# End of the expert part reordered: last up weights in contraction halves, sample tile scattered behind the second down half, final product on three engines

## The chip, the cores and the metric

One core of a Trainium2 chip runs the whole kernel, in float32. The metric is the device time of one execution in microseconds; the median of the runs shown counts. Names of engines: TensorE (PE, its weight loads PEld), VectorE (DVE), ScalarE (ACT), GpSimd (POOL) and SyncE (SP), which issues nearly all DMAs.

## What is computed

One step of a decoder with one layer, for a prompt of 256 tokens and 8 sample tokens, width 1024. The first two thirds of the time go to the mixer (retention and RWKV-7). The change lies in the second part, a mixture of 32 experts (each 1024 to 256 to 1024), of which each token uses two, and in the norm behind it:

```python
def _hier_moe(x, p):
    ...
    h = (jax.nn.silu(jnp.einsum('td,edf->tef', xf, p['expert_w_gate']))
         * jnp.einsum('td,edf->tef', xf, p['expert_w_up']))
    h = h * combine[..., None].astype(h.dtype)
    y = jnp.einsum('tef,efd->td', h, p['expert_w_down'])
    return y.reshape(B, L, D).astype(x.dtype)

def _rmsnorm(x, g):
    xf = x.astype(F32)
    y = xf * lax.rsqrt(jnp.mean(xf * xf, axis=-1, keepdims=True) + RMS_EPS)
    return (y * g.astype(F32)).astype(x.dtype)

x = x + _hier_moe(_rmsnorm(x, p['norm_ffn']), p)
return _rmsnorm(x, norm_final), ...
```

## The kernel before

The 264 tokens lie in three tiles of rows: tile 0 and tile 1 with 128 prompt tokens each, tile 2 with the 8 samples. The residual `x`, the normed input `xn` and the row statistics `stat` stay in SBUF for the whole kernel. The experts run in eight quads of four (`QE` = 4, `NQ` = 8). Each expert has room for 32 tokens (`CAP`), so a quad fills 128 slots; where an expert has more tokens, the whole part is run again as a further round (one round here).

Each quad has three stages: gate, up, down. The weights of one expert and one stage are a piece of 1 MB; a piece lies in SBUF as 128 rows of 8 KB. There are 96 pieces, and a ring of 19 places that SP fills in order (`load_round`, line 1644): ahead of each load SP waits until the stage that used the place before is done (`stage_done`). The four down pieces of the last quad (`LAST` = 92 and on) come as eight halves by output columns (`half_in`, line 1639, rows of 2 KB): first all four left halves, then all four right ones (`last_in`). Behind these SP loads the gain of the final norm into a freed place of the ring (`gfin`, line 1669, when `last_quad` is set), and sends the three output tiles, samples first (`ORDER` = (2, 0, 1), line 1673), each when `y_final` says so.

TensorE runs a written order (`one_round`, line 1808). For quad q: gate product (`gate_up`, line 1761, matmuls at 1770, eight contraction steps of four experts), scatter of the quad before (`scatter`, line 1799: six matmuls of 128 slots by 512 columns that spread the slots' results over the tokens; each needs one of two PSUM banks, so it goes in step with VectorE's adds at line 1987), up product (line 1770 as well), slot weights and gather of the next quad (1753, 1742), turn of the hidden values (1778), down product by column halves (`down`, line 1781, matmuls at 1793). Ahead of each stage `landed` (line 1756) waits for the four pieces. ScalarE copies the left half of the down result to `ysb` (line 1870, `y_copy0`), VectorE the right half (line 2019, `y_copy1`).

The last quad has no next one to hide behind. There `last_scatter` (line 1825) follows each down half at once, for tile 2, 0 and 1, into banks of its own (`end_bank`): left down half, wait for `y_copy0`, three scatters, right down half, wait for `y_copy1`, three scatters. VectorE adds each to `x` (`last_add`, matmul to add at line 1993), ScalarE squares and sums each (line 1880) and makes the root (line 1884 behind the right half; line 1886 keeps the sum of the left one). Last, VectorE takes for each tile the reciprocal (line 2027) and one product x * scale * gain over all 1024 columns (line 2029) into `xn`, from where it is sent. GpSimd's block in this part ends early; it only passes on semaphores of early loads (line 1687). Line 191 is the load of a whole piece.

## Time and profile before

| | |
|---|---|
| runs | 792.84 us median of 3 (791.26 to 793.02) |
| profiled execution | 792.34 us, its span 790.8 us |
| mean granted clock of TensorE | 0.966 |
| busy share | PE 90%, PEld 64%, DVE 49%, ACT 23%, POOL 13% |
| DMA at the end | 401 to 421 GB/s in nine fortieths of the span ahead of the last one, 90 GB/s in that |

The page cuts the span into forty stretches of 19.8 us. TensorE is the busiest engine over the whole, but the stretches from 613 us on show the DMA at nine tenths and more, and the last one neither. So the page says only that the end has to be read apart. A busy share of TensorE counts pipelined matmuls and says little of how long it waited; the chain of waits and the timeline of the last 90 us do.

### The profile page before, as it was taken

To read this page: it belongs to the slowest core of one execution; us is meant where nothing else is said; L and a number is where in the kernel's file an instruction comes from. 1 tells how busy PE (TensorE), PEld (TensorE's weight loads), DVE (VectorE), ACT (ScalarE), POOL (GpSimd) and SP (SyncE) were. 2 spreads that over 40 slices of the span, in tenths; PEclk is the share of its full clock that TensorE was granted. 3 is DMA by queue.
4 is the path that set the end of the run, shared out by engine and by line. 5 is a ranking of instruction groups with operands and counts; after the bars stand their busy time and mean duration, and the time that the engine had idled before them with its cause. 6 is when DMAs were issued, how large, how long until landed. Compare 5 with 4: busy or idle time off the path is not lost. (4 is left out here: it accounts for less than half of the span.)

```text
span 790.8 us, 18035 instructions
## 1 busy us (share of the span) xinstructions
PE 715.1 (90%) x7135; PEld 507.4 (64%) x7135; DVE 387.8 (49%) x992; ACT 183.8 (23%) x451; POOL 105.6 (13%) x112
## 2 busy tenths in 40 slices
PE   2779999999999999999999999996899998696884
PEld 1567877877877777778778776456765653453431
DVE  3124565676576585585675665562413333122224
ACT  3122331331332423413313313031011000000004
POOL 0010041041041041131320411310000000000000
PEclk9989999999999999999999999996899999998988
DMA  9933653844834736635547437936589999999992
GB/s 247 267 105 107 185 129 94 220 108 124 217 93 134 189 86 169 157 106 154 141 108 196 128 120 243 408 96 245 234 341 417 419 417 419 421 416 420 419 401 90
DMA packets 113371, 177.71 MB, mean 225 GB/s; under 512 B 8202, under 2 KB 93540, under 8 KB 100525
## 3 DMA queue, kind: packets, MB, share of 16 engines
q1 hardware_dynamic: 108220, 166.50, 62.8%
q0 software_dynamic: 2944, 9.18, 4.1%
q10 hardware_dynamic: 2160, 1.39, 0.8%
q8 instruction: 33, 0.54, 0.3%
q14 instruction: 14, 0.11, 0.0%
HBM read 168.68 MB, written 8.36 MB: 224 GB/s over the span
## 5 line engine op out<-in xcount | busy, mean ns | idle before, releaser
L315 PE MATMUL banks<-xt,wall 128*128 128x264 f32 (+1 forms) x1024 | 257.4, 399 | 7.2 <-PEq L148 6.4
L315 PEld LDWEIGHTS banks<-xt,wall 128*128 128x128 f32 x1024 | 189.6, 191 | 49.5 <-issue 9.6
L1770 PE MATMUL banks<-ring,xg 128*32 128x256 f32 x1024 | 66.9, 407 | 19.8 <-DMA ring<-in_expert_w_gate_dram 17.9
L1770 PEld LDWEIGHTS banks<-ring,xg 128*32 128x32 f32 x1024 | 38.4, 117 | 49.4 <-issue 34.1
L1742 PE MATMUL banks<-G,xn 128*128 128x128 f32 x384 | 45.8, 280 | 0.0
L1742 PEld LDWEIGHTS banks<-G,xn 128*128 128x128 f32 x384 | 44.5, 195 | 0.1
L1806 PE MATMUL banks<-ysb,SW 128*128 128x512 f32 (+1 forms) x84 | 39.9, 610 | 0.0
L1793 PE MATMUL banks<-ring,hT 128*32 128x512 f32 x256 | 29.3, 595 | 6.2 <-ACT hT L1867 6.2
L315 PE MATMUL banks<-wall,merged 128*128 128x512 f32 (+1 forms) x128 | 34.3, 494 | 0.5 <-DVE merged L1015 0.5
L315 PE MATMUL banks<-xt,wlast 128*128 128x264 f32 x128 | 33.9, 398 | 0.0
L1987 DVE TENSOR_TENSOR x<-x,banks 128x512 f32<-128x512 f32 (+1 forms) x42 | 28.7, 684 | 9.4 <-PE banks L1806 9.4
L2002 DVE SCALAR_TENSOR_TENSOR th<-th,banks 128x256 f32<-128x256 f32 x8 | 3.4, 422 | 50.8 <-ACT th L1861 50.8
L1980 DVE COPY xg<-banks 128x512 f32<-128x512 f32 x8 | 5.5, 691 | 45.9 <-PE banks L1742 45.9
L1323 POOL TENSOR_TENSOR prod<-st,vbc 128x512 f32<-128x512 f32 x8 | 10.3, 1282 | 131.4 <-DMA vbc<-scr_rows 131.4
L1806 PEld LDWEIGHTS banks<-ysb,SW 128*128 128x128 f32 (+1 forms) x84 | 10.3, 155 | 26.0 <-DVE x L1987 19.8
L315 PEld LDWEIGHTS banks<-xt,wlast 128*128 128x128 f32 x128 | 22.9, 194 | 5.3 <-issue 2.7
L897 ACT ACTIVATE mshift<-banks,pt 128x272 f32<-128x272 f32 x24 | 11.7, 489 | 54.7 <-PE banks L315 54.7
L1793 PEld LDWEIGHTS banks<-ring,hT 128*32 128x32 f32 x256 | 7.8, 109 | 21.8 <-issue 17.3
L1229 DVE SCALAR_TENSOR_TENSOR room<-room,dcol,banks 128x256 f32<-128x256 f32 x32 | 13.2, 476 | 16.7 <-PE banks L315 16.7
L315 PEld LDWEIGHTS banks<-wall,merged 128*128 128x128 f32 (+1 forms) x128 | 12.9, 139 | 12.9 <-issue 10.1
L447 PE MATMUL banks<-c_ident,x_tok 128*128 128x128 f32 x16 | 5.5, 445 | 14.6 <-DVE xs_tok L414 14.6
L2019 DVE COPY ysb<-banks 128x512 f32<-128x512 f32 x8 | 5.5, 691 | 23.7 <-PE banks L1793 23.7
(393 smaller groups left out, 1155.1 us busy)
## 6 DMA issues: line engine op xcount, KB each, us to landing
wall<-in_w_in_dram SPq DMA_DIRECT2D x64, 512.0 KB, 4.0
ring<-in_expert_w_gate_dram SPq DMA_DIRECT2D x32, 1024.0 KB, 25.1
ring<-in_expert_w_up_dram SPq DMA_DIRECT2D x32, 1024.0 KB, 26.2
ring<-in_expert_w_down_dram SPq DMA_DIRECT2D x28, 1024.0 KB, 26.5
vbc<-scr_rows SPq DMA_DIRECT2D x16, 640.0 KB, 7.2
wlast<-in_w_in_dram SPq DMA_DIRECT2D x8, 512.0 KB, 4.1
room<-in_state_ret_dram SPq DMA_DIRECT2D x8, 512.0 KB, 5.2
out_ret_s_dram<-room POOLq DMA_DIRECT2D x8, 512.0 KB, 4.0
```

Source lines behind the costliest of these rows:

```text
L315: return nc.tensor.matmul(out, lhsT, rhs, start=start, stop=stop, skip_group_check=loose)
L447: nc.tensor.transpose(psum[kk][:, t * P:(t + 1) * P], sb["x_tok"][:, t, kk * P:(kk + 1) * P], ident[:])
L897: A.activation(mshift[m][:, 1:TX + 1], pj[use % 2][:, 0:TX], ACT.Copy, scale=pt[:, PX["mu_" + nm]:PX["mu_" + nm] + 1]).then_inc(sem(f"mu_{ ...
L1229: last = V.scalar_tensor_tensor(out=snew[:, bs, :], in0=sin_[:, bs, :], scalar=dcol[:, 2:3], in1=M[j][:, 0:2 * P].rearrange("p (b v) -> p ...
L1323: then(G.tensor_tensor(prod[:], st[:], key(3), mult))
L1742: last = mm(XG[kk // 4][:, (kk % 4) * P:(kk % 4 + 1) * P], xn[:, tt, kk * P:(kk + 1) * P], G[q % 2][:, tt].rearrange("p e s -> p (e s)"), ...
L1770: last = mm((GB, UB)[m][quad(i), 0:DE], xg[q % 2][:, kk, quad(i)], place(stage * QE + i)[:, kk * DE:(kk + 1) * DE], start=(kk == 0), stop= ...
L1793: last = mm(YB[hf][quad(i), :], hT[:, f, quad(i)], place(stage * QE + i)[:, at:at + 512], start=(f == 0), stop=(f == DE // P - 1))
L1806: mm(SB[hf][rows(tt), :], SW[q % 2][:, cols(tt)], ysb[:, hf * 512:(hf + 1) * 512], start=True, stop=True).then_inc(sem("scat_mm"), 1)
L1980: V.tensor_copy(xg[q % 2][:, 4:8, :], XG[1][:].rearrange("p (k s) -> p k s", k=4)).then_inc(sem("xg_copy"), 1)
L1987: V.tensor_tensor(x[rows(tt), tt, hc], x[rows(tt), tt, hc], SB[hf][rows(tt), :], add).then_inc(sem("scat_add"), 1)
L2019: V.tensor_copy(ysb[:, 512:1024], YB[1][:, :]).then_inc(sem("y_copy1"), 1)
```

## The change

The four up pieces of the last quad are loaded as eight halves by contraction rows (rows of 4 KB): first all four lower halves (`up_half_in`), then all four upper halves, ahead of the down halves. The last up product waits for the lower halves, runs four contraction steps, waits for the upper ones and runs the rest. The last scatters take the order `ENDING`: tiles 0 and 1 of the left columns behind the left down half; tile 2 of the left columns behind the right down half, ahead of the wait for `y_copy1`; then the three right ones. VectorE's adds and ScalarE's squares follow that order. The final product of tiles 0 and 1 is divided: GpSimd multiplies columns 0 to 511 of `x` by the gain into `xn`, ScalarE then scales these by the reciprocal root in place, and VectorE makes columns 512 to 1023 as before. Tile 2 stays with VectorE whole. SP waits for both halves ahead of sending tile 0 or 1.

```diff
@@ -1628,8 +1628,10 @@
 
 
         LAST = PIECES - QE
+        LAST_UP = LAST - QE
 
         ORDER = (2, 0, 1)
+        ENDING = ((0, 0), (1, 0), (2, 0), (2, 1), (0, 1), (1, 1))
 
         def end_bank(tt, hf):
             return ((psum[6], psum[7], psum[2]), (psum[0], psum[1], psum[3]))[hf][tt]
@@ -1640,6 +1642,11 @@
                 hc = slice(hf * 512, (hf + 1) * 512)
                 sp.dma_start(place(j).rearrange("p (k f) -> p k f", f=D)[:, :, hc],
                              src.rearrange("(p k) f -> p k f", p=P)[:, :, hc]).then_inc(sem(name), 16)
+
+            def k_half_in(sp, j, hf):
+                at = slice(hf * (PIECE // 2), (hf + 1) * (PIECE // 2))
+                src = pieces.weights(j)
+                return sp.dma_start(place(j)[:, at], src.rearrange("(p k) f -> p (k f)", p=P)[:, at])
 
             def load_round(sp, rnd):
                 first = isinstance(rnd, int)
@@ -1653,6 +1660,12 @@
                     if j >= LAST:
                         half_in(sp, j, pieces.weights(j), 0, f"piece_in{j % RING}")
                         continue
+                    if j >= LAST_UP:
+                        k_half_in(sp, j, 0).then_inc(sem("up_half_in"), 16)
+                        if j == LAST - 1:
+                            for late_j in range(LAST_UP, LAST):
+                                k_half_in(sp, late_j, 1).then_inc(sem(f"piece_in{late_j % RING}"), 16)
+                        continue
                     pieces.load(sp, j).then_inc(sem(f"piece_in{j % RING}"), 16)
                 for j in range(LAST, PIECES):
                     half_in(sp, j, a["expert_w_down"][0, NE - QE + j - LAST], 1, "last_in")
@@ -1669,6 +1682,8 @@
                 sp.dma_start(gfin, a["norm_final"].rearrange("(o d) -> o d", o=1).partition_broadcast(P)).then_inc(sem("gfin_in"), 16)
                 for at, tt in enumerate(ORDER):
                     sp.wait_ge(sem("y_final"), at + 1)
+                    if tt < TT:
+                        sp.wait_ge(sem("y_first"), tt + 1)
                     y_out = o["y_p"][0].rearrange("(t p) d -> p t d", p=P)[:, tt, :] if tt < TT else o["y_s"].rearrange("b t d -> (b t) d")
                     sp.dma_start(y_out, xn[rows(tt), tt, :]).then_inc(sem("y_sent"), 16)
                 sp.wait_ge(sem("y_sent"), 48)
@@ -1689,6 +1704,12 @@
                     if j % QE == 0:
                         pool.wait_ge(sem(f"early{j // QE}"), 16 * (QE if EARLY - j > QE else EARLY - j + 4))
                     pool.sem_inc(sem(f"piece_in{j}"), 16)
+                pool.wait_ge(sem("rounds_ready"), 1)
+                n_rounds = pool.value_load(rounds_i[0:1, 0:1], min_val=1, max_val=MAX_ROUNDS)
+                pool.wait_ge(sem("gfin_in"), 16)
+                for tt in range(TT):
+                    pool.wait_ge(sem("scat_add"), n_rounds * (6 * NQ) + (tt - 5 + AHEAD["scat_add"]))
+                    nc.gpsimd.tensor_tensor(xn[:, tt, 0:512], x[:, tt, 0:512], gfin[:, 0:512], mult).then_inc(sem("x2_gain"), 1)
 
             @block.tensor
             def _(pe):
@@ -1764,8 +1785,14 @@
                         pe.wait_ge(sem("xg_copy"), 2 * n + (2 + AHEAD["xg_copy"]))
                         pe.wait_ge(sem("sw_copy"), n + 1)
                         pe.wait_ge(sem("hx_done"), n + AHEAD["hx_done"])
-                    landed(rnd, stage)
+                    by_halves = stage * QE == LAST_UP
+                    if by_halves:
+                        pe.wait_ge(sem("up_half_in"), rnd * (16 * QE) + 16 * QE)
+                    else:
+                        landed(rnd, stage)
                     for kk in range(KT):
+                        if by_halves and kk == KT // 2:
+                            landed(rnd, stage)
                         for i in range(QE):
                             last = mm((GB, UB)[m][quad(i), 0:DE], xg[q % 2][:, kk, quad(i)], place(stage * QE + i)[:, kk * DE:(kk + 1) * DE],
                                       start=(kk == 0), stop=(kk == KT - 1))
@@ -1793,8 +1820,14 @@
                                 last = mm(YB[hf][quad(i), :], hT[:, f, quad(i)], place(stage * QE + i)[:, at:at + 512],
                                           start=(f == 0), stop=(f == DE // P - 1))
                         last.then_inc(sem("stage_done" if hf else "y_half"), 1)
-                        if q == NQ - 1:
-                            last_scatter(n, hf)
+                        if q == NQ - 1 and not hf:
+                            pe.wait_ge(sem("scat_add"), 6 * n + AHEAD["scat_add"])
+                            pe.wait_ge(sem("y_copy0"), n + (1 + AHEAD["y_copy0"]))
+                            last_scatter(ENDING[0:2])
+                    if q == NQ - 1:
+                        last_scatter(ENDING[2:3])
+                        pe.wait_ge(sem("y_copy1"), n + (1 + AHEAD["y_copy1"]))
+                        last_scatter(ENDING[3:6])
 
                 def scatter(n, q):
                     for hf in range(2):
@@ -1822,10 +1855,8 @@
                         turn_h(n, q)
                         down(rnd, n, q)
 
-                def last_scatter(n, hf):
-                    pe.wait_ge(sem("scat_add"), 6 * n + AHEAD["scat_add"])
-                    pe.wait_ge(sem(f"y_copy{hf}"), n + (1 + AHEAD[f"y_copy{hf}"]))
-                    for tt in ORDER:
+                def last_scatter(tiles):
+                    for tt, hf in tiles:
                         mm(end_bank(tt, hf)[rows(tt), :], SW[(NQ - 1) % 2][:, cols(tt)], ysb[:, hf * 512:(hf + 1) * 512], start=True, stop=True).then_inc(sem("scat_mm"), 1)
 
                 loop(pe, one_round)
@@ -1870,20 +1901,24 @@
                         A.copy(ysb[:, 0:512], YB[0][:, :]).then_inc(sem("y_copy0"), 1)
 
                 n_rounds = loop(act, one_round)
+                parted = {tt: at + 1 for at, (tt, hf) in enumerate(ENDING) if not hf}
                 A.activation(junk_end[0:1, 0:1], eps[0:1, 2:3], ACT.Sqrt).then_inc(sem("x2_sq"), 1)
-                for hf in range(2):
+                for at, (tt, hf) in enumerate(ENDING):
                     hc = slice(hf * 512, (hf + 1) * 512)
-                    for at, tt in enumerate(ORDER):
-                        st = stat[rows(tt), tt, :]
-                        act.wait_ge(sem("scat_add"), n_rounds * (6 * NQ) + (3 * hf + at - 5 + AHEAD["scat_add"]))
-                        act.wait_ge(sem("x2_sq"), 3 * hf + at + 1)
-                        A.activation(junk_end[rows(tt), hc], x[rows(tt), tt, hc], ACT.Square, accum_out=st[:, hf:hf + 1]).then_inc(sem("x2_sq"), 1)
-                        act.wait_ge(sem("x2_sq"), 3 * hf + at + 2)
-                        if hf:
-                            act.wait_ge(sem("x2_part"), at + 1)
-                            A.activation(st[:, 2:3], st[:, 1:2], ACT.Sqrt, scale=1.0 / D, bias=st[:, 3:4]).then_inc(sem("x2_root"), 1)
-                        else:
-                            A.activation(st[:, 3:4], st[:, 0:1], ACT.Identity, scale=1.0 / D, bias=eps[rows(tt), 2:3]).then_inc(sem("x2_part"), 1)
+                    st = stat[rows(tt), tt, :]
+                    act.wait_ge(sem("scat_add"), n_rounds * (6 * NQ) + (at - 5 + AHEAD["scat_add"]))
+                    act.wait_ge(sem("x2_sq"), at + 1)
+                    A.activation(junk_end[rows(tt), hc], x[rows(tt), tt, hc], ACT.Square, accum_out=st[:, hf:hf + 1]).then_inc(sem("x2_sq"), 1)
+                    act.wait_ge(sem("x2_sq"), at + 2)
+                    if hf:
+                        act.wait_ge(sem("x2_part"), parted[tt])
+                        A.activation(st[:, 2:3], st[:, 1:2], ACT.Sqrt, scale=1.0 / D, bias=st[:, 3:4]).then_inc(sem("x2_root"), 1)
+                    else:
+                        A.activation(st[:, 3:4], st[:, 0:1], ACT.Identity, scale=1.0 / D, bias=eps[rows(tt), 2:3]).then_inc(sem("x2_part"), 1)
+                for tt in range(TT):
+                    act.wait_ge(sem("x2_gain"), tt + 1)
+                    act.wait_ge(sem("x2_inv"), tt + 2)
+                    A.activation(xn[:, tt, 0:512], xn[:, tt, 0:512], ACT.Copy, scale=stat[:, tt, 3:4]).then_inc(sem("y_first"), 1)
 
             @block.vector
             def _(dve):
@@ -1986,10 +2021,10 @@
                             dve.wait_ge(sem("scat_mm"), 6 * n + (2 * tt + hf + 1 + AHEAD["scat_mm"]))
                             V.tensor_tensor(x[rows(tt), tt, hc], x[rows(tt), tt, hc], SB[hf][rows(tt), :], add).then_inc(sem("scat_add"), 1)
 
-                def last_add(n, hf):
-                    hc = slice(hf * 512, (hf + 1) * 512)
-                    for at, tt in enumerate(ORDER):
-                        dve.wait_ge(sem("scat_mm"), 6 * n + (3 * hf + at + 1 + AHEAD["scat_mm"]))
+                def last_add(n, first, last):
+                    for at, (tt, hf) in enumerate(ENDING[first:last], first):
+                        hc = slice(hf * 512, (hf + 1) * 512)
+                        dve.wait_ge(sem("scat_mm"), 6 * n + (at + 1 + AHEAD["scat_mm"]))
                         V.tensor_tensor(x[rows(tt), tt, hc], x[rows(tt), tt, hc], end_bank(tt, hf)[rows(tt), :], add).then_inc(sem("scat_add"), 1)
 
                 def one_round(rnd):
@@ -2013,11 +2048,11 @@
                             one_hot(rnd * NQ + (q + 2), q + 2)
                         if q == NQ - 1:
                             V.tensor_scalar(pos[:], pos[:], -float(CAP), None, add).then_inc(sem("pos_shifted"), 1)
-                            last_add(n, 0)
+                            last_add(n, 0, 2)
                         dve.wait_ge(sem("stage_done"), 3 * n + 3)
                         dve.wait_ge(sem("scat_mm"), 6 * n + AHEAD["scat_mm"])
                         V.tensor_copy(ysb[:, 512:1024], YB[1][:, :]).then_inc(sem("y_copy1"), 1)
-                    last_add(rnd * NQ + (NQ - 1), 1)
+                    last_add(rnd * NQ + (NQ - 1), 2, 6)
                     dve.wait_ge(sem("pos_shifted"), rnd + 1)
 
                 loop(dve, one_round)
@@ -2026,8 +2061,9 @@
                     dve.wait_ge(sem("x2_root"), at + 1)
                     V.reciprocal(stat[rows(tt), tt, 3:4], stat[rows(tt), tt, 2:3]).then_inc(sem("x2_inv"), 1)
                     dve.wait_ge(sem("x2_inv"), at + 1)
-                    V.scalar_tensor_tensor(out=xn[rows(tt), tt, :], in0=x[rows(tt), tt, :], scalar=stat[rows(tt), tt, 3:4],
-                                           in1=gfin[rows(tt), :], op0=mult, op1=mult).then_inc(sem("y_final"), 1)
+                    hc = slice(512 if tt < TT else 0, D)
+                    V.scalar_tensor_tensor(out=xn[rows(tt), tt, hc], in0=x[rows(tt), tt, hc], scalar=stat[rows(tt), tt, 3:4],
+                                           in1=gfin[rows(tt), hc], op0=mult, op1=mult).then_inc(sem("y_final"), 1)
 
 
 # ---- launch: one core; inputs and outputs as the reference has them ----
```

## Rows read from the trace of the kernel before

**Rows 1.** Chain that ended last, 700 to 791 us: start, us, what.

```profile
726.63 26.19 DMA ring<-in_expert_w_gate_dram
...
752.95 5.68 PE banks L1770 x64
758.64 5.21 PE banks L1806 x11
...
775.13 1.90 PE banks L1793 x16
...
784.50 1.28 DVE xn L2029
```

**Rows 2.** Timeline of TensorE and its weight loads: start, us, engine, line, idle before.

```profile
772.16 0.12 PEld L1829 LDWEIGHTS banks<-ysb,SW 128*8 128x8 f32 x2 [1.75 <-issue]
...
773.14 0.30 PEld L1829 LDWEIGHTS banks<-ysb,SW 128*128 128x128 f32 x2 [0.86 <-issue]
...
777.98 2.93 PE L1829 MATMUL banks<-ysb,SW 128*8 128x512 f32 x6 [0.99 <-DVE ysb L2019]
```

**Rows 3.** Short stretches: busy us of PE, PEld, DVE, ACT, POOL; clock; DMA; GB/s.

```profile
752.00:754.00 2.00, 1.05 (x12) 0.68 (x16) 0.00 (x0) 0.00 (x0) 0.00 (x0) 0.50 1.01 418
...
769.00:769.50 0.50, 0.10 (x4) 0.10 (x8) 0.00 (x0) 0.28 (x1) 0.00 (x0) 1.00 1.05 389
...
774.00:774.50 0.50, 0.50 (x2) 0.19 (x1) 0.19 (x1) 0.50 (x2) 0.00 (x0) 1.00 0.17 66
...
785.50:785.80 0.30, 0.00 (x0) 0.00 (x0) 0.28 (x1) 0.00 (x0) 0.00 (x0) 0.50 1.07 437
...
786.40:786.70 0.30, 0.00 (x0) 0.00 (x0) 0.00 (x0) 0.00 (x0) 0.00 (x0) 0.50 0.82 302
...
787.90:788.20 0.30, 0.00 (x0) 0.00 (x0) 0.00 (x0) 0.00 (x0) 0.00 (x0) 0.50 0.13 41
```

**Rows 4.** Timeline of SP's DMA issues: start, us that SP is held, line.

```profile
728.81 2.14 SPq L191 DMA_DIRECT2D ring<-in_expert_w_up_dram  x1
...
755.32 4.33 SPq L1641 DMA_DIRECT2D ring<-in_expert_w_down_dram  x1
...
762.23 1.03 SPq L1641 DMA_DIRECT2D ring<-in_expert_w_down_dram  x1
...
767.88 0.34 SPq L1669 DMA_DIRECT2D ring<-in_norm_final_dram  x1
...
784.42 1.72 SPq L1673 DMA_DIRECT2D out_y_p_dram<-xn  x2
```

**Rows 5.** List of DMA issues, 690 to 791 us: KB each, median us to landing.

```profile
ring<-in_norm_final_dram SPq DMA_DIRECT2D x1, 512.0 KB, 7.0
```

**Rows 6.** Timeline of VectorE and ScalarE, 764 to 791 us.

```profile
767.82 0.42 DVE L2007 SCALAR_TENSOR_TENSOR th<-th,banks 128x256 f32<-128x256 f32 x1 [2.83 <-PE banks L1770]
...
779.03 0.67 DVE L1993 TENSOR_TENSOR x<-x,banks 8x512 f32<-8x512 f32 x1 [1.20 <-PE banks L1829]
...
779.74 0.63 ACT L1880 ACTIVATE ring<-x 8x512 f32<-8x512 f32 x1 [2.72 <-DVE x L1993]
```

**Rows 7.** Groups by line and shape, GpSimd and ScalarE: busy us, mean ns, idle before.

```profile
L1323 POOL TENSOR_TENSOR prod<-st,vbc 128x512 f32<-128x512 f32 x8 | 10.3, 1282 | 131.4 <-DMA vbc<-scr_rows 131.4
L1435 ACT ACTIVATE vbc<-x,xstat 8x1024 f32<-8x1024 f32 x1 | 1.1, 1148 | 0.2 <-DVE xstat L1473 0.2
```

**Rows 8.** Timeline of GpSimd and VectorE, 450 to 452 and 530 to 537 us.

```profile
450.53 1.49 POOL L1330 TENSOR_TENSOR st<-st,prod 128x512 f32<-128x512 f32 x1
451.24 0.69 DVE L1152 COPY xn<-banks 128x512 f32<-128x512 f32 x1
...
530.36 2.36 POOL L1496 TENSOR_TENSOR xn<-vbc,gbc 8x1024 f32<-8x1024 f32 x1 [12.55 <-ACT vbc L1435]
...
531.77 2.71 DVE L1486 SCALAR_TENSOR_TENSOR xn<-x,xstat,gbc 128x1024 f32<-128x1024 f32 x1
...
534.53 1.97 DVE L1486 SCALAR_TENSOR_TENSOR xn<-x,xstat,gbc 128x1024 f32<-128x1024 f32 x1
```

## The prediction

> **What bounds the kernel now.** Four views, in this order. First the chain that ended last, over the last 90 us [rows 1]: up to 752.8 us the end is set by the stream of expert weights (a landing 26.19 us behind its issue is the last DMA in the chain); from 752.95 no DMA stands in it any more. It goes gate product of the last quad (5.68), scatter of the quad before (5.21), up product, silu and turn, first down half, copy, three scatters, second down half (1.90), copy, three scatters (2.93 [rows 2]), and at the end three whole-row products on VectorE one after the other, of which the last, 1.28, is shown. So anything gained must come out of the 38 us behind 752.95, and only the part from the first three scatters on is really altered. Second, TensorE's weight loads and scatters there [rows 2]: they show what one scatter costs and where TensorE stands idle. Third, the DMA's share and rate in short stretches [rows 3] and the times at which SP issues [rows 4]: they say how much slack the landings have once TensorE comes earlier, and what the output transfers take; the time to landing of one transfer comes from the list of DMA issues [rows 5]. Fourth, single instructions of VectorE, ScalarE and GpSimd [rows 6 to 8], for the prices.
>
> **A. The sample's scatter moves behind the second down half.** Before, TensorE runs sample, tile 0, tile 1 of the first half, then the second down half. Weights of the sample's scatter load at 772.16, those of tile 0 at 773.14 [rows 2]: the sample takes 0.98 us. Without it all that follows, the second down half first, starts 0.98 earlier: 775.1 [rows 1] becomes 774.1. The moved scatter now stands between the second down half and the wait for `y_copy1`. There TensorE was idle 0.99 us [rows 2], the time VectorE needs to copy; 0.98 into 0.99 is covered. It costs up to 0.1 if it ends late. On VectorE the order is copy, add (sample, half 0), add (sample, half 1) and so on. On the old clock (second down half at 775.1) the copy is done just ahead of 777.98, which it releases; the new add can start 1.05 behind its scatter (as 779.03 behind 777.98 [rows 2, 6]), so at 778.05, and takes 0.67; the next add begins at 779.03 as before. ScalarE gets one square (0.63) and one small Identity more there, together the 1.0 that lies between two of its squares; from 778.75 to 779.75, where its next square began at 779.74 [rows 6]. If it slips a little, its roots have slack, because VectorE is still in the sample's whole-row product when tile 0's root comes. So A is worth 0.98, at the least 0.85.
>
> A holds only if the second down half has landed by 774.1. Its landing isn't in the chain before. The norm gain, 512 KB, is queued behind it and landed at 767.88 + 7.0 = 774.9 [rows 4, 5]; its bytes end at about 774.4 (66 GB/s in the last stretch with any, 774.0 to 774.5 [rows 3]). The last engine carries 32 KB of it, 1.3 us at 389/16 GB/s, so its weights ended at about 773.1; with the 0.5 us that the gain's own landing took behind its last bytes, the weights landed at 773.6 (an estimate). That leaves 0.5 us.
>
> **B. The up weights by contraction halves.** The same bytes, in rows of 4 KB instead of 8 KB. No row shows a 4 KB load stream of weights; 8 KB rows moved at 418 GB/s and the down halves with 2 KB rows at 389 [rows 3]. 4.19 MB take 10.0 us at the one and 10.8 at the other: the price lies between 0 and 0.75 us. A fixed cost for each row puts 4 KB nearer to 8 KB (a third of the way, 0.25), and I take 0.25. Could it be a gain? Only if rows of 4 KB ran faster than those of 8 KB, which the order of the two rows speaks against; and a gain there would shorten nothing, since the up weights aren't waited for: scatters hold TensorE until 758.64 + 5.21 = 763.85 [rows 1], while the up weights land about 10.2 us behind the gate's 752.8, at 763.0. The first halves land near 758, the second near 763.3, and TensorE asks for these only halfway through the product, near 765.8. So the split gives nothing here, and hides its own price there. At the second down half it is 773.6 + 0.25 = 773.85, still under 774.1; at the upper bound it is 774.35 and takes 0.3 or more off A. The four waits in mid-product are met when they are reached. The nearest row is a wait that wasn't met: from the gate's landing (726.63 + 26.19 = 752.82) to the product's start 752.95 it is 0.13 [rows 1]. I take 0, bound 0.13, and below nothing only if fewer products in one go ran faster, for which no row speaks.
>
> SP issues four DMAs more, and the down halves behind them. An issue of 1 MB in 128 rows took 2.14 us, one of 0.5 MB in 256 rows 4.33 while 8 KB rows drained, 1.03 at the end [rows 4]: the queue is full by rows and SP waits for places. Eight halves of 128 rows then take about 8 x 2.5 = 20 us, from 728.8 to 749, and the eight down halves, with rows that drain faster by then, end near 765 instead of 763.3. The queue stays full, so the engines don't notice; the gain's issue at 767.88 waits for the last quad anyway. What is queued behind SP's new order is the down weights, and who waits for them is TensorE at 769.4 and 774.1.
>
> **C. The final product on three engines.** VectorE does columns 512 to 1023 of the two prompt tiles. A product of 1024 columns is 1.28, one of 256 took 0.42 [rows 1, 6]: 1.12 ns a column, so 512 columns are 0.71, saving 0.57 a tile. ScalarE scales the first half when the reciprocal is there: Copy with a scale per row on 1024 columns took 1.15 [rows 7], so some 0.65 for 512, beginning beside VectorE's half and ending with it; no table was loaded for that Copy between two Sqrts. Tile 0 is ready 0.55 earlier, tile 1 1.1 earlier (the sample's 1.27 stays whole and ahead of both). GpSimd's x * gain, 1.28 each [rows 7], can start when the gain has landed, 774.9 to 775.2, and is done by 777.8; ScalarE asks for it at 782.1. It is hidden by 4 us.
>
> Here a contention has to be weighed. GpSimd multiplied at 530.36 for 2.36 us; a VectorE product with two SBUF inputs that started in that time took 2.71, its twin just after 1.97 [rows 8]. A VectorE copy out of PSUM at 451.24, inside a GpSimd product of 1.49, took its usual 0.69 [rows 8]. In the new kernel the GpSimd products lie beside `y_copy1` and the adds, which read PSUM and at most one SBUF operand: 0 in my sum. The Trainium skill, page "SBUF — State Buffer", section "Who interferes with whom", states the same split: two SBUF inputs contend with a GpSimd instruction that reads SBUF, one doesn't; and page "Perfetto Trace Analysis", section "Optimizing Scalar/DVE Operations", warns that moving work between these two might not help. By that warning the sum would lose what the GpSimd products hold up; the rows bear it out only for VectorE products with two SBUF inputs, which run here from 780.7 on, behind the GpSimd products.
>
> **D. The output transfers.** Before, tile 0 is issued at 784.42, tile 1 at 785.8; bytes flow from about 785.2 to 788.0 with hardly a gap [rows 3, 4], 1.05 MB in 2.7 us. After, both issues come closer together (0.75 apart), so the second queues behind the first and the end follows tile 0: 0.98 + 0.55 = 1.53, plus about 0.1 from the dip at the seam (302 GB/s [rows 3]). The rest of tile 1's 1.1 is lost in the queue. What is late next is the DMA itself, and the 2.8 us behind its last byte.
>
> Sum: 0.98 + 0.55 + 0.1 = 1.6 us. The profiled run took 792.34 (span 790.8), which is 0.5 below the median 792.84; so 790.7 for that run, and 791.2 from the median. The three runs shown spread over 1.8 us, so 0.2% (1.6 us), about what a measurement of this kernel can tell from no change, lies right at my forecast.
>
> **Rivals.**
> *Landing binds.* The second down half, slowed by 4 KB rows, lands at 774.35 to 774.6: A shrinks to 0.5, the sum to 1.1: 791.7. For it: slack of 0.2 to 0.5 in an estimate. Against: the price must be at its upper end.
> *No queueing at the outputs.* The full 0.98 + 1.1 = 2.1: 790.7. It needs 1.05 MB in 2.2 us, 475 GB/s; the fastest stretch was 437 [rows 3]. Most of it is excluded, a part (at 437, 2.4 us) isn't.
> *GpSimd blocks VectorE after all*, PSUM operands or not: the second product, 776.3 to 777.6, holds `y_copy1` back from 776.16 to 777.6. That is 1.4 off: 792.6. Against: the copy of 0.69 inside a GpSimd product [rows 8]. The warning of the Trainium skill's page "Perfetto Trace Analysis" would come out like this.
> *Slower: SP starves the queue.* If each up half took a down half's 4.33, SP would be through them at 763.4 and, at 1.03 to 1.25 each, through the down halves near 772.5; with at least 4 us to land the second half comes at 776.5 or later, 1.4 behind the old start. It is slower from 775.7 on; at 777 or more the price is over 1.3, 794.2. Against: a half has the 128 rows of a piece, which took 2.14.
>
> **How the numbers follow.** Forecast 0.55; landing binds 0.22; no queueing 0.12; GpSimd blocks 0.05; starved queue 0.06. Spread of the runs moves a median by about 0.5. The forecast lies on the 0.2% bound: of its 0.55, 0.31 go to faster; of the landing case 0.07, of no queueing 0.11: faster 0.49. Slower 0.06, same 0.45. The range runs from 790.2 (no queueing, less 0.5) to 792.5 (landing at its worst, plus 0.5).
>
> **What would show it.** A: second down half starting 0.9 to 1.0 us earlier behind the start of the up product, and no DMA named as its releaser; the sample's scatter inside the copy's gap. B: up product without a DMA wait and not longer than before; rate of its stretch between 389 and 418. C: VectorE halves of 0.7, ScalarE beside them, GpSimd products done before 778. D: issues of tiles 0 and 1 0.75 apart, bytes gapless for 2.5 to 2.7 us. I am wrong if the second down half waits for its landing, if the copy or adds stretch beside GpSimd, or if the two output transfers take another time together than apart.

## The result, and the profile after

The changed kernel took 789.92 us in the median of 20 runs, the kernel before 791.14 in 20 runs beside it: ratio 0.9981, 95% interval 0.9973 to 0.9989. By the ratio it is faster by 1.5 us, between 0.9 and 2.1; the two medians lie 1.2 apart. That is just inside the 0.2% that the prediction named as about the least that can be told from no change, though the interval does not reach 1. The profiled execution has a span of 788.5 us.

The chain that ended last in the changed kernel (start, us, what; line 1797 is the gate and up product, 1839 the scatter of the quad before, 1860 the last scatters, 1820 the down product, 2054 the copy) answers to [rows 1]:

```profile
725.94 26.20 DMA ring<-in_expert_w_gate_dram
...
752.28 5.56 PE banks L1797 x64
757.84 5.10 PE banks L1839 x11
...
771.26 0.14 issue
771.40 1.95 PE banks L1860 x4
773.35 1.90 PE banks L1820 x16
...
775.36 0.70 DVE ysb L2054
776.06 0.04 issue
776.11 2.95 PE banks L1860 x6
...
782.17 0.72 ACT xn L1921
```

The gate weights landed at 752.14 (725.94 + 26.20), where they landed at 752.82 before. That 0.68 of the span's 2.3 us lies ahead of everything the change touches. So from here on two clocks are used that leave it out: the time from the gate's landing to the span's end, 37.98 us before and 36.36 after, and the tail, from the first weight load of the last scatters to the span's end, 18.64 before (772.16 [rows 2] to 790.8) and 17.13 after. The first is 1.62 shorter, the second 1.51; the other 0.11 is the gate product, 5.56 here and 5.68 before. Spans are given to 0.1 us, so a tail is good to 0.05. The timeline of the changed kernel has the pieces; it answers to [rows 2, 4, 6]:

```profile
771.37 0.30 PEld L1860 LDWEIGHTS banks<-ysb,SW 128*128 128x128 f32 x2 [1.75 <-issue]
...
773.28 0.16 PEld L1820 LDWEIGHTS banks<-ring,hT 128*32 128x32 f32 x8 [0.76 <-DMA ring<-in_expert_w_down_dram]
...
774.56 2.50 POOL L1712 TENSOR_TENSOR xn<-x,ring 128x512 f32<-128x512 f32 x2 [242.62 <-DMA ring<-in_norm_final_dram]
...
775.36 0.69 DVE L2054 COPY ysb<-banks 128x512 f32<-128x512 f32 x1 [1.28 <-PE banks L1820]
776.08 0.68 DVE L2028 TENSOR_TENSOR x<-x,banks 8x512 f32<-8x512 f32 x1
...
779.08 0.69 DVE L2028 TENSOR_TENSOR x<-x,banks 128x512 f32<-128x512 f32 x1 [0.17 <-PE banks L1860]
...
779.87 1.27 DVE L2065 SCALAR_TENSOR_TENSOR xn<-x,xstat,ring 8x1024 f32<-8x1024 f32 x1
...
781.25 0.75 DVE L2065 SCALAR_TENSOR_TENSOR xn<-x,xstat,ring 128x512 f32<-128x512 f32 x1
781.31 1.58 ACT L1921 ACTIVATE xn<-xn,xstat 128x512 f32<-128x512 f32 x2 [0.37 <-DVE xstat L2062]
...
782.11 1.19 SPq L1688 DMA_DIRECT2D out_y_p_dram<-xn  x2
```

Read it in steps. The second down product starts 1.91 us behind the first scatter's weights where it was 2.90 (775.06 less 772.16): 0.99 for the sample's scatter. The row at 773.28 names the down weights as releaser, but its idle time, 0.76, is that of the kernel before, and the last semaphore event of those weights stands in the trace at 773.13, 0.15 earlier. The sample's scatter ran inside the copy's time, and the right scatters start 0.04 behind the copy's end, where it was 0.14: a further 0.09 in all (2.83 from second down product to right scatters, 2.92 before). The moved scatter is not the cause of that, as the up halves alone will show. The products of 512 columns take 0.75 on VectorE and two on ScalarE 1.58; tile 0 is issued at 782.11, 3.03 behind the start of the last add (779.08). In the kernel before, with its issue at 784.42 [rows 4], it was 3.47:

```profile
780.95 0.69 DVE L1993 TENSOR_TENSOR x<-x,banks 128x512 f32<-128x512 f32 x1 [0.17 <-PE banks L1829]
```

From tile 0's issue to the end it is 6.39 us, and 6.38 before. So the tail's 1.51 is 0.99, 0.09 and 0.44, and nothing from the outputs.

GpSimd's two products ran from 774.56 for 2.50, beside a copy of 0.69 and an add of 0.68, which are no longer than elsewhere. Short stretches of the changed kernel (columns as in [rows 3]):

```profile
750.00:760.00 10.00, 7.71 (x69) 3.89 (x70) 1.32 (x3) 0.38 (x1) 0.00 (x0) 0.69 1.02 408
...
783.00:783.30 0.30, 0.00 (x0) 0.00 (x0) 0.00 (x0) 0.00 (x0) 0.00 (x0) 1.00 1.01 410
783.30:783.60 0.30, 0.00 (x0) 0.00 (x0) 0.00 (x0) 0.00 (x0) 0.00 (x0) 0.80 0.97 382
...
785.10:785.40 0.30, 0.00 (x0) 0.00 (x0) 0.00 (x0) 0.00 (x0) 0.00 (x0) 0.50 0.98 382
785.40:785.70 0.30, 0.00 (x0) 0.00 (x0) 0.00 (x0) 0.00 (x0) 0.00 (x0) 0.50 0.49 178
```

Both output tiles leave without a gap from about 782.95 to 785.55, 2.6 us. Much earlier, the stretch that holds the 4 KB rows, with some 8 KB rows at its start, moved at 408 GB/s, against 418 for the 8 KB rows and 389 for the 2 KB ones [rows 3].

### The profile page after: what moved, and what is told of

It is laid out like the page before. It is cut to its first block and busy times, and to the rows that moved or that the text cites. A ratio compares the mean times of both kernels' runs of the same rounds, so it can differ in the third digit from the quotient of the medians.

```text
span 788.5 us, 18054 instructions
## 1 busy us (share of the span) xinstructions
PE 713.6 (91%) x7135; PEld 506.6 (64%) x7135; DVE 385.3 (49%) x992; ACT 185.3 (23%) x453; POOL 108.0 (14%) x114
## 3 DMA queue, kind: packets, MB, share of 16 engines
q0 software_dynamic: 2944, 9.18, 4.1%
## 5 line engine op out<-in xcount | busy, mean ns | idle before, releaser
L1797 PE MATMUL banks<-ring,xg 128*32 128x256 f32 x1024 | 66.3, 405 | 20.1 <-DMA ring<-in_expert_w_gate_dram 18.1
L1712 POOL TENSOR_TENSOR xn<-x,ring 128x512 f32<-128x512 f32 x2 | 2.5, 1268 | 242.6 <-DMA ring<-in_norm_final_dram 242.6
```

Source lines behind the costliest of these rows:

```text
L1797: last = mm((GB, UB)[m][quad(i), 0:DE], xg[q % 2][:, kk, quad(i)], place(stage * QE + i)[:, kk * DE:(kk + 1) * DE], start=(kk == 0), stop= ...
```

## The experiments

Two kernels can differ by a microsecond or more in where the gate's weights land, with the same code ahead of it. Each run is therefore read by its ratio and by the two clocks above. The table has all of them; the landing of the gate is the issue of its last piece plus its time in the chain.

| run | gate landed | landing to end | tail | ratio to before, 95% interval |
|---|---|---|---|---|
| before | 752.82 | 37.98 | 18.64 | |
| changed kernel | 752.14 | 36.36 | 17.13 | 0.9981 (0.9973 to 0.9989) |
| sample moved, alone | 749.99 | 36.81 | 17.49 | 0.9983 (0.9971 to 0.9995) |
| three engines, alone | 753.31 | 37.39 | 18.16 | 0.9995 (0.9981 to 1.0008) |
| up halves, alone | 751.73 | 37.77 | 18.53 | 0.9996 (0.9985 to 1.0008) |
| changed, without up halves | 754.28 | 36.42 | 17.17 | 0.998 (0.9964 to 0.9995) |
| changed, GpSimd late | 751.99 | 37.51 | 18.34 | one execution |
| changed, tile 1 alone divided | 749.86 | 36.84 | 17.56 | one execution |
| changed, scatter ahead of the gate | 751.44 | 36.26 | (17.68) | 0.9989 (0.9978 to 1.0) |
| changed, sample last | 752.10 | 35.5 | 16.31 | 0.9967 (0.9955 to 0.9978) |
| sample last, scatter ahead of the gate | 751.82 | 35.48 | (16.98) | 0.996 (0.9946 to 0.9974) |

In the two kernels with the scatter ahead of the gate, no gate wait stands in the chain; its landing is taken as 26.20 behind its issue (eight of the other nine profiles have 26.19 or 26.20 there, one 26.32). Their tails are in brackets, because a wait lies inside them.

**The sample's scatter alone.** Of the change, this and the like order in VectorE's adds and ScalarE's squares:

```diff
+        ENDING = ((0, 0), (1, 0), (2, 0), (2, 1), (0, 1), (1, 1))
...
-                        if q == NQ - 1:
-                            last_scatter(n, hf)
+                        if q == NQ - 1 and not hf:
+                            pe.wait_ge(sem("scat_add"), 6 * n + AHEAD["scat_add"])
+                            pe.wait_ge(sem("y_copy0"), n + (1 + AHEAD["y_copy0"]))
+                            last_scatter(ENDING[0:2])
+                    if q == NQ - 1:
+                        last_scatter(ENDING[2:3])
+                        pe.wait_ge(sem("y_copy1"), n + (1 + AHEAD["y_copy1"]))
+                        last_scatter(ENDING[3:6])
```

> The move of the sample's scatter alone: whole up pieces, one whole-row product per tile on VectorE as before. The tail, from the first weight load of the last scatters to the span's end, is 18.64 us before (772.16 to 790.8) and 17.13 after (771.37 to 788.5). My theory, each part worth what it frees: 17.65 (0.98 less than before), ratio to before 0.9988. Rival, the landing of the second down half takes the wait's place: that product starts under 0.6 us earlier and the tail is 18.1 or more, ratio 0.9994. Rival, the three-engine product alone made the gain: 18.6, ratio 1.000.

The tail is 17.49, 1.15 less than before; the second down product starts 1.92 behind the first weight load. The timeline of this kernel, issue of the two prompt tiles:

```profile
780.51 1.73 SPq L1680 DMA_DIRECT2D out_y_p_dram<-xn  x2
```

That is 11.20 behind the first weight load (769.31), where it was 12.26: 1.06, of which 0.98 is the scatter and the rest the earlier start behind the copy. The other 0.09 of the tail lies behind that issue, 6.29 where it was 6.38, about what the rounding of two spans can make. The rival that a landing takes the place of the scatter would have left 18.1. It is out: the last down weights landed at 770.75, 0.48 ahead of the second down product.

**The divided product alone.** On VectorE, GpSimd and ScalarE:

```diff
+                    hc = slice(512 if tt < TT else 0, D)
...
+                    nc.gpsimd.tensor_tensor(xn[:, tt, 0:512], x[:, tt, 0:512], gfin[:, 0:512], mult).then_inc(sem("x2_gain"), 1)
+                    A.activation(xn[:, tt, 0:512], xn[:, tt, 0:512], ACT.Copy, scale=stat[:, tt, 3:4]).then_inc(sem("y_first"), 1)
```

> The divided final product alone; up pieces whole, scatters in the old order (GpSimd's waits shifted by one add to fit it). My theory: tile 0 issued 0.55 us earlier, outputs queue, tail 18.64 - 0.65 = 18.0, ratio 0.9992. Rival, no queueing at the outputs: tail 17.5, ratio 0.9986. Rival, GpSimd holds up the adds or the copy beside it: these take over 0.69 us each, tail 18.6 or more.

The tail is 18.16, 0.48 less than before, near the 18.0 of the queueing outputs and far from 17.5. Tile 0 was issued 11.72 behind the first weight load, 0.54 earlier; 0.09 of that is the earlier start behind the copy again, so the division gives 0.45. The copy and the adds took 0.69 at most, so the rival that GpSimd holds them up is out too. The ratio alone, with an interval of 0.27%, would not have told the theories apart.

**The up halves alone.**

```diff
+                    if j >= LAST_UP:
+                        k_half_in(sp, j, 0).then_inc(sem("up_half_in"), 16)
...
+                        if by_halves and kk == KT // 2:
+                            landed(rnd, stage)
```

> The split of the last up loads and of their wait alone. My theory: nothing on the path, tail 18.6, ratio 1.000 (0.9995 to 1.0005), up product as long as before (3.9 us behind the scatter), queue of SP longer held. Rival, rows of 4 KB are dear: last down half lands late, second down product waits for a DMA, ratio 1.0005 or more. Rival, the split is what gains: up product starts or ends earlier against the gate's landing, by 0.3 us or more, ratio 0.9995 or less.

Tail 18.53 (0.11 less) and ratio 0.9996 with 1 inside its interval. The up product was not waited for on either side, so neither rival shows. The 0.11 is in the main the earlier start behind the copy. The kernel before, and this one, in their chains:

```profile
777.84 0.14 issue
777.98 2.95 PE banks L1829 x6
```

```profile
776.65 0.04 issue
776.69 2.95 PE banks L1851 x6
```

This kernel keeps the old order, with the sample's scatter ahead of the second down half, and TensorE stands idle 0.90 us beside the copy; still the scatters start 0.04 behind it. The three engines alone show 0.04 as well. So neither the moved scatter nor a busy TensorE gives it. What all the changed kernels share is the rewritten `last_scatter`: ahead of the right scatters the kernel before waits for `scat_add` and then for `y_copy1`, these for `y_copy1` alone. Ahead of the left scatters every kernel has both waits, and 0.14 in the chain (771.26 in that above). That the dropped wait is the cause fits, but no run changes it alone.

**Everything but the up halves.**

```diff
-                    if j >= LAST_UP:
-                        k_half_in(sp, j, 0).then_inc(sem("up_half_in"), 16)
-                        ...
-                    by_halves = stage * QE == LAST_UP
+                    by_halves = False
```

> The changed kernel with whole up pieces again, so moved scatter and divided product together. My theory: tail as after, 17.1, ratio to before 0.998. Rival, the 4 KB rows cost at the second down half: that product starts 0.1 to 0.3 us earlier against the first scatter than in the changed kernel (1.91 us), tail 16.9, ratio 0.9977. Rival, the halves gain: tail or up stage longer by 0.3 us or more, ratio 0.9985 or more.

Tail 17.17 against 17.13, ratio 0.998 against 0.9981: the other two parts together, with the rewritten waits, are the whole gain, 1.47 of 1.51. The second down product starts 1.92 behind the first weight load here, 1.91 with the halves, so at 4 KB rows it did not start later either. But its weights landed 0.38 ahead of it here and 0.15 with the halves: the halves take slack and give nothing.

**GpSimd beside VectorE's own products.**

```diff
                 pool.wait_ge(sem("gfin_in"), 16)
+                pool.wait_ge(sem("x2_root"), 1)
                 for tt in range(TT):
```

> The changed kernel, with GpSimd's two products held back until the sample's root is there (778.9 on the changed kernel's clock), so that they run beside VectorE's own final products, which read two SBUF operands. My theory, contention between two such products as in the trace of before: the sample's product (1.27 us in the changed kernel) or the one behind it is lengthened or late by about 1 us, tail 17.13 + 0.5 to 2.5. Rival, no contention: VectorE's products keep 1.27 and 0.75, GpSimd ends at about 781.5, ScalarE needs it only by 782.1 for tile 1, tail 17.1 to 17.3.

The tail is 18.34, 1.2 longer. From the last add's start to tile 0's issue it is 4.12 instead of 3.03, which is 1.09 of it; some 0.09 more is the second down product, 2.00 behind the first weight load, which here waited for its weights (landed at 773.12, started at 773.16). Timeline of this kernel:

```profile
779.04 3.47 POOL L1713 TENSOR_TENSOR xn<-x,ring 128x512 f32<-128x512 f32 x2 [247.39 <-PEq L1639]
...
779.75 1.63 DVE L2066 SCALAR_TENSOR_TENSOR xn<-x,xstat,ring 8x1024 f32<-8x1024 f32 x1
...
781.49 1.57 DVE L2066 SCALAR_TENSOR_TENSOR xn<-x,xstat,ring 128x512 f32<-128x512 f32 x1
...
783.09 1.27 SPq L1688 DMA_DIRECT2D out_y_p_dram<-xn  x2
783.17 0.75 DVE L2066 SCALAR_TENSOR_TENSOR xn<-x,xstat,ring 128x512 f32<-128x512 f32 x1
```

All this is from one execution of this kernel. The sample's product is 1.63 instead of 1.27, tile 0's half 1.57 instead of 0.75, GpSimd's pair 3.47 instead of 2.50. Tile 1's half, after GpSimd was done at 782.51, has 0.75 again. The Trainium skill ("SBUF — State Buffer", "SBUF: two separate sides") says that a VectorE instruction with two SBUF inputs and a GpSimd one that reads SBUF exclude one another for a whole instruction. The trace fits that to 0.2 us: GpSimd's second product ends 1.13 behind the sample's product (781.38), and tile 0's half ends 0.55 behind GpSimd, where alone they take 1.25 and 0.75. The Trainium skill (same page, "Who interferes with whom") also says that a VectorE instruction with at most one SBUF input, outside the modes that use both ports, does not contend, and the changed kernel agrees with its 0.69 and 0.68 above.

**Tile 1 alone divided.**

```diff
-                    hc = slice(512 if tt < TT else 0, D)
+                    hc = slice(512 if tt == 1 else 0, D)
```

and GpSimd, ScalarE and SP's second wait for tile 1 alone.

> The changed kernel with tile 0's final product whole on VectorE again; only tile 1 is divided. Tile 0 is then issued as with the moved scatter alone (11.20 us behind the first weight load of the last scatters, 10.74 in the changed kernel), tile 1 about 0.75 behind it. My theory, the outputs queue and the end follows tile 0: tail 17.4 to 17.6, as without any division (17.49). Rival, the end follows tile 1's issue: tail 16.9 to 17.0.

Tail 17.56. The two prompt tiles were issued like this:

```profile
780.34 1.28 SPq L1688 DMA_DIRECT2D out_y_p_dram<-xn  x2
```

Tile 0 comes 11.20 behind the first weight load (769.14), as without any division, tile 1 0.95 behind it, as this row's length less its last issue of 0.33 shows. Tile 1's gain of some 0.4 us is gone in the queue: 17.56 against 17.49 with nothing divided. So the end follows tile 0, in this one execution.

**The scatter of the quad before, ahead of the last gate product.**

```diff
+                        if q == NQ - 1:
+                            scatter(rnd * NQ + (q - 1), q - 1)
                         gate_up(rnd, n, q, 0)
-                        if q:
+                        if q and q < NQ - 1:
                             scatter(rnd * NQ + (q - 1), q - 1)
```

with VectorE's `add_back` moved likewise.

> The changed kernel with, in the last quad alone, the scatter of the quad before (and VectorE's adds to it) moved ahead of the gate product, into the time in which TensorE waits for the gate weights. TensorE could then start the last second down half about 2.5 us earlier behind the gate's landing (21.14 us behind it in the changed kernel). My theory: the landing of the down weights, 20.8 to 21.1 behind the gate's, takes over, and only 0 to 0.4 us come of it; the second down half has a DMA as releaser; ratio to before 0.9975 to 0.9981. Rival, the landing has slack of 1 us and more: the product starts under 20 us behind the gate's landing, ratio 0.9965 or less.

Timeline of TensorE in this kernel:

```profile
761.94 3.21 PE L1797 MATMUL banks<-ring,xg 128*32 128x256 f32 x32 [3.33 <-DMA ring<-in_expert_w_up_dram]
...
767.26 1.92 PE L1820 MATMUL banks<-ring,hT 128*32 128x512 f32 x16 [1.08 <-DMA ring<-in_expert_w_down_dram]
...
772.61 1.92 PE L1820 MATMUL banks<-ring,hT 128*32 128x512 f32 x16 [0.60 <-DMA ring<-in_expert_w_down_dram]
```

And its chain, where a DMA now stands right ahead of the second down product:

```profile
761.36 11.21 DMA ring<-in_expert_w_down_dram
772.57 0.04 issue
```

Now the up product waits in its middle, for the upper halves, and both down products wait for their weights: 772.61 is 21.17 behind the gate's landing (751.44). In the changed kernel it was 773.28 less 752.14, 21.14. TensorE now idles 3.33 us in the up product and the second down product did not move, so the landing stands within 0.15 us of where the changed kernel's scatters end. The ratio, 0.9989, is above the 0.9975 to 0.9981 that I expected, with an interval that overlaps the changed kernel's; by the clock behind the gate it is 0.1 us ahead. Nothing was won.

**The sample last.**

```diff
-        ORDER = (2, 0, 1)
-        ENDING = ((0, 0), (1, 0), (2, 0), (2, 1), (0, 1), (1, 1))
+        ORDER = (0, 1, 2)
+        ENDING = ((0, 0), (1, 0), (2, 0), (0, 1), (1, 1), (2, 1))
...
+                    for ready in {4: (0, 1), 5: (2,)}.get(at, ()):
+                        scaled(ready)
```

where `scaled` is ScalarE's scaling, called behind tile 1's root for tiles 0 and 1 and behind the sample's root for that; the sample is divided like the others.

> The changed kernel with the sample tile last in the right scatters and in the final products, its product divided over three engines too, and ScalarE scaling tiles 0 and 1 ahead of the sample's square. My theory, the end follows tile 0's issue until another row is later: tile 0 issued 9.4 behind the first weight load (10.74 before), tile 1 10.2, sample 12.1; outputs end with the sample, tail 16.1, ratio to before 0.9970. Rival, the sample's chain, now last, costs what the tiles win: tail 17.0 or more, ratio 0.998 or more.

Tail 16.31, ratio 0.9967 (0.9955 to 0.9978): it beats the kernel before. Against the changed kernel it is ahead by 0.8 to 0.9 us on the two clocks; the two ratios' intervals overlap a little. Timeline:

```profile
779.79 0.75 DVE L2067 SCALAR_TENSOR_TENSOR xn<-x,xstat,ring 128x512 f32<-128x512 f32 x1
779.85 1.58 ACT L1905 ACTIVATE xn<-xn,xstat 128x512 f32<-128x512 f32 x2
...
780.65 1.19 SPq L1687 DMA_DIRECT2D out_y_p_dram<-xn  x2
...
782.40 0.15 DVE L2064 RECIPROCAL xstat<-xstat 8x1 f32<-8x1 f32 x1 [1.00 <-ACT xstat L1919]
...
783.44 0.35 SPq L1687 DMA_DIRECT2D out_y_s_dram<-xn  x1
```

Tile 0 is issued 9.36 behind the first weight load (771.29) instead of 10.74. The sample, 8 rows, now leaves last, at 783.44, 12.15 behind it; it waits for its own square and root (reciprocal at 782.40). It takes back part of tile 0's 1.38: the tail is 0.82 shorter than the changed kernel's. The order, the division of the sample and the earlier scaling were changed together here, and no run has them apart.

**Both orders together.**

> The sample tile last in the right scatters and the final products, and the scatter of the quad before ahead of the last gate product as well. From the gate's landing to the span's end the changed kernel takes 36.36 us, with the sample last 35.5, with the scatter first 36.26 (landing taken as 26.20 behind the last gate piece's issue). My theory, the landing of the down weights holds the second down product at 21.1 behind the gate's landing whatever TensorE does ahead of it: 35.4, ratio to before 0.996 to 0.9975, as with the sample last alone. Rival, the two orders add up with a hidden gain of TensorE: 34.5 or less, ratio 0.9955 or less.

From landing to end 35.48 against 35.5, ratio 0.996, interval overlapping that of the sample last. The second down product started 21.05 behind the gate's landing. Its weights landed at 772.82 and it started at 772.87: the landing holds it, as in the scatter ahead of the gate.

## Why the prediction was wrong, step by step

**The step that failed is the last line of the sum: 1.6 us off the median of three runs, "so 790.7 for that run, and 791.2 from the median", with "spread of the runs moves a median by about 0.5".** The saving itself came out at 1.5 us. The base was off: the kernel before has a median of 791.14 in 20 runs, 1.7 below the 792.84 of the three shown, and 789.92 fell 0.3 below my range. The term that was mis-sized is that spread, 0.5 where it was 1.7. The three runs are the first of those 20, and of all medians of three among the 20 a third lie more than 0.5 from 791.14. The traces show where the spread lies. In the eleven profiles the gate's weights landed between 749.86 and 754.28, with the same code ahead of them. One issue of SP at the mixer's end (line 1406 in the kernel before) already lies between 490.09 and 493.21, 3.1 us apart; from it to the landing the time varies by 2.1. So the larger part of the wander is there before the experts begin, far from the change; what makes it stays open. I had the three runs' range in hand, 791.26 to 793.02, with the median near its top. The range's upper end, 792.5, doesn't follow from its own terms either: 791.7 plus 0.5 is 792.2.

**The sum, 1.6:** the tail is 1.51 shorter. That this is so near is partly luck: C gave 0.11 less than forecast, the 0.1 of D never came, and 0.09 came from a place where I had put nothing.

**A, 0.98, at the least 0.85:** measured 0.99. The cover I named, 0.99 us of idle TensorE beside the copy, held. The further 0.09 behind the copy I hadn't seen; it comes with the old order too.

**The landing, "773.6 (an estimate)" and 773.85 with the 4 KB rows:** the trace of the kernel before has the landing at 773.57, so the estimate held; that is 20.75 behind the gate's 752.82. The four kernels with whole up pieces have 20.75 to 20.8 there, the seven with halves 21.0 to 21.1, some 0.3 later where I took 0.25. The changed kernel's product came at 21.14, so the margin that I put at 0.25 was 0.15. With GpSimd late, the same code up to there, the landing did bind, by 0.09. The rival "landing binds" failed by that little.

**B:** 4.19 MB at 408 instead of 418 GB/s are 0.25 us, as taken; by the landings, the up weights end 10.25 behind the gate's instead of 9.99. It hid, and the split gained nothing; it took more than half of the slack that A lived on. The waits in mid-product cost nothing, as taken: from the end of the gate product to VectorE's step behind the up product it is 9.18 on both sides. SP was through the down halves at 763.1, not 765, and was held 2.14 us for six of the eight up halves, as for a whole piece (1.50 and 5.25 for the other two): the starved queue is out.

**C, tile 0 0.55 earlier:** the halves took 0.75 on VectorE and 0.72 on ScalarE where I had 0.71 and 0.65, and ScalarE's half, which starts 0.06 later, ends last; from the last add's start to tile 0's issue it is 3.03 where it was 3.47, a gain of 0.44. With the division alone it was 0.54 from the first weight load, 0.09 of that behind the copy.

**D, the end follows tile 0, plus 0.1:** the first is shown by the kernel with tile 1 alone divided. The 0.1 is not there: from tile 0's issue to the end it is 6.39 against 6.38, though the bytes flow some 0.1 us shorter.

**GpSimd:** no contention where the products lie, and a strong one where VectorE has two SBUF inputs, 1.09 us up to tile 0's issue. My 4 us of cover is what kept it out: GpSimd was done before VectorE's own products began.

**The chances:** the measured change is 0.19%, and I had written that my forecast lay on the 0.2% bound; 0.49 for faster and 0.45 for same were the price of that.

## What to carry to other kernels

Forecast a change as a difference, and take the base from many runs: here the wander of the unchanged first 750 us was larger than the change, and only clocks that start at a landing next to the change could read its parts. Where several engines and a stream end together, ask for each gain which of them is next: the sample's scatter gave its whole microsecond because the weights had landed 0.15 us before, and clearing TensorE's way further gave nothing. Rewriting code for one reason can move time for another: 0.09 came in kernels that kept the old order of scatters, and only runs of the parts alone could tell. At the end of this kernel the order counted: with the large tiles sent first and the small one behind them the tail was 0.82 shorter.

## What the runs showed of the hardware

- The last scatters start 0.04 us behind the copy that releases them where the program has one wait ahead of them, with TensorE idle before as well as busy, and 0.14 where it has two. That the number of waits is the cause is not shown.
- A GpSimd product and a VectorE product with two SBUF inputs stretch each other (VectorE's 0.75 to 1.57 and 1.27 to 1.63, GpSimd's pair 2.50 to 3.47); a VectorE add or copy that reads PSUM isn't touched (0.68, 0.69).
- Weights in rows of 4 KB instead of 8 KB, 4.19 MB of them, landed some 0.3 us later (10.25 behind the gate's landing instead of 9.99, and the down weights behind them 21.0 to 21.1 instead of 20.75 to 20.8).
- SP was held 2.14 us per issue for rows of 8 KB and, in six of eight issues, for rows of 4 KB, 128 rows each, though the latter are half the bytes. The down halves behind these, of 256 rows, then held it 0.6 to 2.5 us, where two of them had held it 4.3 behind 8 KB rows [rows 4]. Timeline of SP in the changed kernel:

```profile
728.13 2.14 SPq L1649 DMA_DIRECT2D ring<-in_expert_w_up_dram  x1
...
748.08 1.54 SPq L1643 DMA_DIRECT2D ring<-in_expert_w_down_dram  x1
...
759.37 2.49 SPq L1643 DMA_DIRECT2D ring<-in_expert_w_down_dram  x1
...
761.90 1.20 SPq L1643 DMA_DIRECT2D ring<-in_expert_w_down_dram  x1
```
